# Softmax weights of group A and of pairs 0 and 1 turned by VectorE blocks and a DMA round trip instead of TensorE transposes

**Profiler page.** One profiled execution on the slowest core, in us unless ns is written; L12 is line 12 of the kernel. 1 busy time (PEld: TensorE's weight loads), 2 busy tenths in 40 slices (PEclk: granted clock), 3 DMA queues, 4 the chain that ended last, 5 costly groups with the idle time before them and its releaser, 6 DMA issues.

```text
span 168.2 us, 3130 instructions; the slowest of 8 cores (167.1 to 168.2 us)
## 1 busy us (share of the span) xinstructions
PE 164.5 (98%) x1219; PEld 143.0 (85%) x1219; DVE 117.1 (70%) x205; ACT 98.7 (59%) x176; POOL 38.8 (23%) x33
## 2 busy tenths in 40 slices
PE   7999999999999999999999999999999999999993
PEld 7999999999999898788888588776687888798893
DVE  0567768979799896998995844985944810896512
ACT  3489978900691854939674369776385422964300
POOL 3930000029800001928304404622300000000000
PEclk9999999999999999999999999999999999999999
DMA  6899899990008158048178879998370198930012
GB/s 142 209 287 314 208 281 323 289 360 31 8 1 208 40 181 300 23 148 310 49 262 239 239 103 224 216 370 199 57 221 6 5 226 178 311 157 4 0 66 64
DMA packets 11791, 28.84 MB, mean 171 GB/s; under 512 B 1176, under 2 KB 3712, under 8 KB 10496
## 3 DMA queue, kind: packets, MB, share of 16 engines
q1 hardware_dynamic: 11776, 28.64, 59.4%
HBM read 28.07 MB, written 0.56 MB: 170 GB/s over the span
## 4 chain that ended last, share of the span: by engine, by line
PE 98%; DVE 0%; issue 0%; POOL 0%; POOLq 0%
PE ps L1148 28%; PE ps L1089 16%; PE ps L1091 16%; PE ps L1090 16%; PE ps L1085 8%; PE ps L1286 4%; PE ps L1214 3%; PE ps L1166 3%; PE ps L1313 3%; PE ps L1245 1%; PE ps L1264 1%; DVE o_sb L1080 0%; PE ps L1326 0%; PE ps L1332 0%; PE ps L1198 0%
## 5 line engine op out<-in xcount | busy, mean ns | idle before, releaser
L815 DVE TENSOR_TENSOR w_lo<-w_raw,w_hi 128x1024 fp32r<-128x1024 f32 (+1 forms) x28 | 37.5, 1368 | 13.9 <-ACT w_hi L525 13.9
L525 ACT CAST w_hi<-w_raw 128x1024 fp32r<-128x1024 f32 (+1 forms) x28 | 26.5, 986 | 14.7 <-DVE x_sq L809 7.6
L1148 PE MATMUL ps<-kf_hi,hT_hi 128*128 128x256 f32 (+1 forms) x128 | 34.3, 287 | 0.0
L1148 PE MATMUL ps<-kf_hi,hT_lo 128*128 128x256 f32 (+1 forms) x128 | 34.0, 283 | 0.0
L1148 PE MATMUL ps<-kf_lo,hT_hi 128*128 128x256 f32 (+1 forms) x128 | 33.8, 282 | 0.0
L1089 PE MATMUL ps<-w_hi,hT_hi 128*128 128x512 f32 x64 | 25.8, 402 | 0.0
L1091 PE MATMUL ps<-w_hi,hT_lo 128*128 128x512 f32 x64 | 25.0, 390 | 0.0
L1090 PE MATMUL ps<-w_lo,hT_hi 128*128 128x512 f32 x64 | 25.0, 390 | 0.0
L1148 PEld LDWEIGHTS ps<-kf_hi,hT_hi 128*128 128x128 f32 x128 | 23.6, 193 | 0.0
L1148 PEld LDWEIGHTS ps<-kf_hi,hT_lo 128*128 128x128 f32 x128 | 23.2, 188 | 0.0
L1148 PEld LDWEIGHTS ps<-kf_lo,hT_hi 128*128 128x128 f32 x128 | 23.1, 188 | 0.0
(11 more groups left out here) (173 smaller groups left out, 304.0 us busy)
## 6 DMA issues: line engine op xcount, KB each, us to landing
w_raw<-w_main_in SPq DMA_DIRECT2D x10, 1024.0 KB, 8.2
xs<-xT_in SPq DMA_DIRECT2D x15, 256.0 KB, 6.9
kf_raw<-w_kf_in SPq DMA_DIRECT2D x8, 260.0 KB, 8.2
spare_lo<-c_rows_dram SPq DMA_DIRECT2D x8, 256.0 KB, 8.1
w_raw<-w_out_in SPq DMA_DIRECT2D x2, 1024.0 KB, 8.0
last_raw<-w_out_in SPq DMA_DIRECT2D x2, 1024.0 KB, 13.7
kv_raw<-xqT_in SPq DMA_DIRECT2D x2, 512.0 KB, 15.2
w_raw<-w_sm_in SPq DMA_DIRECT2D x2, 512.0 KB, 5.5
```

The lines of the kernel that those rows point to most:

```text
L525: nc.scalar.copy(w_hi[SLOT[chunk]][:, ks, 0:c], raw_of(chunk)[:, ks, 0:c]).then_inc(s_whi, 1)
L815: nc.vector.tensor_tensor(w_lo[s][:, ks, 0:c], raw_of(chunk)[:, ks, 0:c], f32(w_hi[s][:, ks, 0:c]), ALU.subtract).then_inc(s_wlo, 1)
L1148: mm = nc.tensor.matmul(dst, (hT_hi, hT_hi, hT_lo)[term][:, t, k, :], (kf_hi, kf_lo, kf_hi)[term][:, k, cols_k], start=(k == 0 and term == ...
```

**Timings so far.**

| | before |
|---|---|
| median of 3 runs | 169.86 us (169.72 to 169.87) |
| profiled execution, time | 169.99 us |
| its span, slowest core | 168.2 us |
| TensorE matmul busy | 164.5 us (98%) |
| VectorE busy | 117.1 us (70%) |
| ScalarE busy | 98.7 us (59%) |
| GpSimd busy | 38.8 us (23%) |
| DMA | 28.84 MB, mean 171 GB/s |

**Computes.**

```python
h = rms_norm(x, norm_gain)                          # x: (1, 1024, 1024) float32
qa, ka, va, ga, qb, kb, vb, gb, fb = jnp.split(h @ w_in, SPLITS, axis=-1)
# group A: 8 heads of 64, 2 key heads; query chunk c reads key chunks c-1 and c
s = qa @ ka.T / 8 + t5_bias                         # heads normed; 64 queries x 128 keys
m = max(s.max(-1), sink); p = exp(s - m); ya = p / (p.sum(-1) + exp(sink - m)) @ va
# group B: 8 heads of 64, causal over all 1024 keys, c = cumsum(log_sigmoid(fb + b_forget))
s = qb @ kb.T / 8 + c_t - c_s                       # masked where s > t
yb = softmax(s) @ vb
y = concat(ya * silu(ga), yb * silu(gb))
out = x + y @ w_out                                 # 1024 x 1024
```

**Change tried.** The weights of group A and of pairs 0 and 1 are transposed in 32x32 blocks by VectorE, stored to a DRAM tensor and loaded back with the blocks in their places; the weighing reads them through access patterns of 32 columns. Pairs 2 and 3 are turned by TensorE as before. The query transposes QA are moved into the middle of V3, the order of the lists of ScalarE, VectorE, TensorE and SyncE changes, the value projections use other PSUM banks, and the weights of WO0 get semaphores of their own.

```diff
@@ -44,6 +44,9 @@
 EPS = 1e-6
 BIG = 1e30
 HALF = 512
+BLOCK = 32
+BY_DRAM = 2
+PAIR_KEYS = HALF + SEQ
 
 HOLD = 5
 WARM_UPS = 12
@@ -64,9 +67,8 @@
 KEY_TILES = NORMED[:8]
 
 TURNS = [(n, "dve" if n in ("K1", "K3", "KA", "K5", "K7") else "act") for n in TURNED_FIRST] + [
-    ("L0", "act"), ("H0", "dve"), ("J0", "act"), ("A0", "act"), ("A1", "dve"),
-    ("L1", "act"), ("H1", "dve"), ("J1", "act"), ("gate_a", "act"),
-    ("L2", "act"), ("H2", "dve"), ("J2", "act"), ("L3", "act"), ("H3", "dve"), ("J3", "act"), ("gate_b", "act")]
+    turn for p in range(BY_DRAM, NP) for turn in [("gate_a", "act")][:p == NP - 1] + [
+        (f"L{p}", "act"), (f"H{p}", "dve"), (f"J{p}", "act")]] + [("gate_b", "act")]
 
 LOW, HIGH, REV = 0, 1, 2
 NX = NT + 3
@@ -83,7 +85,8 @@
 LOW_BANK = 3
 HIGH_BANK = 4
 TURN_BANKS = (7, 1, 5)
-V_BANKS = (0, 6)
+PV_BANKS = (0, 6)
+V_BANKS = (6, 0, 0, 1, 0, 0, 0, 1)
 
 Y_PARTS = [slice(0, 4), slice(4, 6), slice(6, 8)]
 
...
@@ -124,8 +127,11 @@
         kv_raw = place("kv_raw", [P, 2, NK, P], F32, r_kv + 8192)
         rev_hi, rev_lo = (place(f"rev_{n}", [P, NK, P], F32R, r_rev + o) for n, o in (("hi", 0), ("lo", 4096)))
         kv_hi, kv_lo = (place(f"kv_{n}", [P, 2, NK, P], F32R, r_kv + o) for n, o in (("hi", 0), ("lo", 8192)))
-        prob_high = [place(f"prob_high{i}", [P, 2, HALF], F32, r_kv + 4096 * i) for i in range(2)]
-        prob_low = [place(f"prob_low{i}", [P, 1, HALF], F32, r_kv + 8192 + 2048 * i) for i in range(2)]
+        prob_high = place("prob_high", [P, 2, HALF], F32, r_kv)
+        prob_low = place("prob_low", [P, 1, HALF], F32, r_kv + 10240)
+        blocks_b = place("blocks_b", [P, 4, 12, BLOCK], F32, r_kv + 4096)
+        prob_high3 = place("prob_high3", [P, 2, HALF], F32, r_kv + 4096)
+        prob_low3 = place("prob_low3", [P, 1, HALF], F32, r_kv + 8192)
         prob_a = place("prob_a", [P, NP, 2, P], F32, r_kv + 12288)
         x_res, o_sb = (place(n, [P, 2, HALF], F32, r_kv + o) for n, o in (("x_res", 0), ("o_sb", 4096)))
         y_T = place("y_T", [P, 2, NP, P], F32, r_kv + 12288)
...
+        blocks_a = place("blocks_a", [P, 4, 2 * NP, BLOCK], F32, r_n)
         kn = place("kn", [P, HALF], F32, r_n + 4096)
         c_rows = place("c_rows", [NH * NT, P], F32, r_n + 6144)
         gate_a = place("gate_a", [P, WID], F32, r_n + 6144)[:, :]
...
@@ -306,13 +321,33 @@
             return spare_lo[:, p % 2, :, :] if u else spare_hi[:, p % 2, 1:2, :]
 
         def pT_b(p, u):
-            return spare_lo[:, 2 + p, :, :] if u else spare_hi[:, 2 + p, 1:2, :]
-
-        def pT_tile(p, u, k):
-            return pT_b(p, u)[:, k // 4, k % 4 * P:(k % 4 + 1) * P]
+            return (spare_lo[:, 2 + p, :, :] if u else spare_hi[:, 2 + p, 1:2, :]).rearrange("p b c -> p (b c)")
+
+        def pT_tile(p, u, k, r):
+            if p >= BY_DRAM:
+                return pT_b(p, u)[:, k * P:(k + 1) * P][:, seat(r, u, p)]
+            half = ((u + p) % 2 == 1) != (r == 1)
+            return pT_b(p, u).rearrange("p (g k q) -> p g k q", g=4, q=BLOCK)[:, 2 * half:2 * half + 2, k, :]
 
         def prob_b(p, u):
-            return (prob_high if u else prob_low)[p % 2]
+            if p > BY_DRAM:
+                return prob_high3 if u else prob_low3
+            return prob_high if u else prob_low
+
+        def store_blocks(eng, blocks, i):
+            tiles = blocks.shape[2]
+            run = tiles * BLOCK
+            for g in range(4):
+                dst = bass.AP(tensor=turned_dram.tensor, offset=P * PAIR_KEYS * i + g * run,
+                              ap=[[4 * run, BLOCK], [4 * run * BLOCK, 4], [1, run]])
+                eng.dma_start(dst, blocks[g * BLOCK:(g + 1) * BLOCK].rearrange("p j k q -> p j (k q)")).then_inc(
+                    s_blocks[i], 16)
+
+        def load_turned(eng, dst, i, first_tile, tiles, run, done):
+            eng.wait_ge(s_blocks[i], 64)
+            src = bass.AP(tensor=turned_dram.tensor, offset=P * PAIR_KEYS * i + first_tile * BLOCK,
+                          ap=[[4 * run, P], [run, 4], [1, tiles * BLOCK]])
+            eng.dma_start(dst, src).then_inc(done, 16)
 
         def score_bank(p, u):
             if u == 0:
...
@@ -361,8 +396,6 @@
                     ks = slice(4 * half, 4 * half + 4)
                     if chunk == "SM":
                         sp.dma_start(w_raw[:, ks, 0:2 * KV], w_sm[:, ks, :]).then_inc(s_w[half], 16)
-                    elif chunk == "WO0":
-                        sp.dma_start(w_raw[:, ks, :], w_out[:, ks, 0:HALF]).then_inc(s_w[half], 16)
                     else:
                         m = ["V", "QB", "QA", "GA", "GB"].index(chunk)
                         sp.dma_start(w_raw[:, ks, :], w_main[m, :, ks, :]).then_inc(s_w[half], 16)
@@ -413,17 +446,49 @@
                 for u in range(2):
                     window = bass.AP(tensor=toep_dram.tensor, offset=r * TOEP, ap=[[1, CHUNK], [2 * TOEP, NP], [1, P]])
                     sp.dma_start(prob_a[seat(r, u), :, u, :], window).then_inc(s_spread, 16)
+            def store_b(p):
+                sp.wait_ge(s_tr, unit_no(p, 1))
+                store_blocks(sp, blocks_b[:, :, :, :], p)
+
+            def store_a():
+                sp.wait_ge(s_tra, 1)
+                store_blocks(sp, blocks_a[:, :, :, :], BY_DRAM)
+
+            def load_a():
+                load_turned(sp, pT_a[:, :, :, :, :].rearrange("p g j u q -> p g (j u q)"), BY_DRAM, 0, 2 * NP,
+                            2 * NP * BLOCK, s_turned[2 * BY_DRAM])
+
+            def load_b(p):
+                sp.wait_ge(s_proj, proj_no(f"V{p + 2}"))
+                for u in range(2):
+                    load_turned(sp, pT_b(p, u).rearrange("p (g r) -> p g r", g=4), p, 4 * u, 4 + 4 * u, PAIR_KEYS // 4,
+                                s_turned[2 * p + u])
+
+            def load_out(b, half):
+                ks = slice(4 * half, 4 * half + 4)
+                if b == 0:
+                    sp.wait_ge(s_wlo, split_no("GB", 2 * half + 1))
+                    sp.dma_start(w_raw[:, ks, :], w_out[:, ks, 0:HALF]).then_inc(s_w0[half], 16)
+                else:
+                    sp.wait_ge(s_S, unit_no(3, 1))
+                    sp.dma_start(last_raw[:, ks, :], w_out[:, ks, HALF:DM]).then_inc(s_last[half], 16)
+
             load_c(1)
+            load_w("GB", [0])
             load_c(2)
-            load_w("GB")
+            store_b(0)
+            load_w("GB", [1])
+            store_a()
             load_c(3)
-            load_w("WO0")
-
-            sp.wait_ge(s_S, unit_no(3, 1))
-            for half in range(2):
-                ks = slice(4 * half, 4 * half + 4)
-                sp.dma_start(last_raw[:, ks, :], w_out[:, ks, HALF:DM]).then_inc(s_last[half], 16)
-            sp.wait_ge(s_T, turned_no("J2"))
+            store_b(1)
+            load_a()
+            load_b(0)
+            load_out(0, 0)
+            load_b(1)
+            load_out(0, 1)
+            load_out(1, 0)
+            load_out(1, 1)
+            sp.wait_ge(s_T, turned_no("J3"))
             sp.dma_start(x_res[:, :, :], x_tok.rearrange("p (b c) -> p b c", b=2)).then_inc(s_res, 16)
             for i, (b, cols_o) in enumerate(O_PIECES):
                 sp.wait_ge(s_osb, i + 1)
...
@@ -619,22 +690,17 @@
                 nc.scalar.activation(pr, pr, ACT.Exp, scale=-1.0, bias=mx_b[:, m:m + 1],
                                      accum_out=den_b[:, m:m + 1]).then_inc(s_E, 1)
 
-            def store_low(p):
-                act.wait_ge(s_T, turned_no(f"L{p}"))
-                nc.scalar.copy(pT_b(p, 0)[:, 0, :], ps[:, turned_bank(f"L{p}"), :]).then_inc(s_Ta, 1)
-
-            def store_last(p):
-                act.wait_ge(s_T, turned_no(f"J{p}"))
-                nc.scalar.copy(pT_b(p, 1)[:, 1, :], ps[:, turned_bank(f"J{p}"), :]).then_inc(s_Ta, 1)
-
-            def store_probs_a():
-                act.wait_ge(s_T, turned_no("A0"))
-                act.wait_ge(s_cum, 1)
-                nc.scalar.copy(pT_a[:, :, 0, :], turned("A0")).then_inc(s_Ta, 1)
-
             def store_gate_T(i):
                 act.wait_ge(s_T, turned_no(("gate_a", "gate_b")[i]))
                 nc.scalar.copy(gate_T[i], turned(("gate_a", "gate_b")[i])).then_inc(s_Ta, 1)
+
+            def store_low(p):
+                act.wait_ge(s_T, turned_no(f"L{p}"))
+                nc.scalar.copy(pT_b(p, 0), ps[:, turned_bank(f"L{p}"), :]).then_inc(s_Ta, 1)
+
+            def store_last(p):
+                act.wait_ge(s_T, turned_no(f"J{p}"))
+                nc.scalar.copy(pT_b(p, 1)[:, HALF:2 * HALF], ps[:, turned_bank(f"J{p}"), :]).then_inc(s_Ta, 1)
 
             def store_y_hi(part):
                 if part == 0:
@@ -716,37 +782,34 @@
             exp_scores(0, 0)
             exp_scores(0, 1)
             store_turned("QA")
-            store_low(0)
             split_hi("GA", [3])
             store_v(3)
-            store_last(0)
             exp_a()
             nc.scalar.preload_act_table_set("exp_and_others")
             tanh_gate(0, gate_a)
```

(166 more changed lines are left out.)

**Effect.** The edit saved 0.65% of the run time.

The changed kernel takes 168.91 us (median of 20 runs, 168.15 to 170.03) against 170.12 us for the kernel before beside it: a ratio of 0.9935, 95% interval 0.9919 to 0.9952. It is faster by 1.2 us. The forecast was a gain of 3.3 us, and 168.91 us lies above the range of 165.5 to 168.2 us.

The account below looks back on a forecast made before the run. The prediction took TensorE, busy 98%, to bound the kernel: 169.86 us less 3.7 for removed transposes, plus 0.1 for moved query transposes and 0.3 for stall, gives 166.56 us, or 166.6, with a range of 165.5 to 168.2 us.

Parts of the forecast that it names:

- TensorE bounds the kernel: Whole kernel: TensorE is busy 98% of the span; only matmul work taken off it or a new wait moves the time.
- the transposes taken off are worth 3.7 us: TensorE, pairs 0 and 1 and group A: 32 transposes of 128x128 removed save 3.7 us, all on the path.
- the moved query transposes: Query transposes inside the third values product: 0.1 us allowed for the extra change of operand kind on TensorE.
- VectorE's results would stay ahead: VectorE, 70% busy, should stay ahead of the scores needing its results, since a whole projection lies between two score stages.
- the DMA round trips are asked for only at the weighings, far later: Block transposes' trips through DRAM: their results are needed only at the weighings, far later; no time was charged for them.
- VectorE's own work: Five block transposes on VectorE, 4,096 elements a lane in all: estimated at 4.9 us, less three evictions that go.
- Stall in the tail: Gate and first output product: TensorE arrives 3.7 us earlier, weights and splits move less; slack 1.9 us, 0.3 us stall allowed.
- The late weights that the forecast feared: WO0 weights, loaded behind the last GB split, and VectorE's splits of them before the gate don't move as much as TensorE.

**Why the prediction missed its range though the transposes were worth what it said.**

**That TensorE bounds the kernel: right.** TensorE was 98% of the chain before, and taking work off it made the kernel faster, 168.91 us against 170.12 us (ratio 0.9935, interval 0.9919 to 0.9952).

**That the transposes taken off are worth 3.7 us, less 0.1 us for the moved query transposes: right.** From pair 0's scores to the first output product TensorE took 60.9 us before. Without its new waits the changed kernel would take 57.27 us, an estimate added up from the traces: 41.52 us outside the two stretches that vary, 13.62 us for the first (from the fifth values product to the weighing of group A) at its shortest, and 2.13 us for the second (from the turn of the gate to the first output product) as before. That is 3.6 us less. The quickest core in any trace, with the store issued earlier, took 57.44 us. With TensorE at a mean granted clock of 0.83 the same program took 186.32 us against 190.08 us, 3.8 us less. That bears out the sign and rough size only, since the same work takes longer there (66.3 us for this part of the kernel, without a wait).

**The step that failed: that VectorE's results would stay ahead, and that the DMA round trips are asked for only at the weighings, far later.** VectorE's own work was sized well: the five block transposes took 5.1 us on core 0, forecast 4.9. But the outgoing half of the round trip has an earlier customer. VectorE itself waits for pair 0's store, because pair 1's 32x32 blocks go into the same tile. On core 0 the store was issued from 100.45 us and landed at 116.2 us, and VectorE stood 4.2 to 5.9 us on the eight cores. A little under 4 us of that is slack; beyond it, pair 2's bias, exps and evictions come late and TensorE waits. On the slowest core the first stretch took 15.36 us instead of 13.62: 1.74 us lost. With the store issued ahead of 1.8 MB of weights and bias rows, its four issues landed in 3.1 to 5.9 us instead of 11.3 to 13.9, none of four full-clock cores waited for it, and all took 13.61 or 13.62 us. That shows this cause.

**Stall in the tail, put at 0.3 us for late weights of the first output product and a late gate: right that something is lost there, wrong here in cause and size.** On core 0 the gate was scaled at 148.66 us (147.97 + 0.69) and turned at 149.62, so it held. TensorE stood inside the last weighing instead, 0.5 to 1.1 us on six of eight cores, waiting for no semaphore, each time ahead of the same matmul (after 8 of the last 32). It resumed 2.3 to 2.7 us after the start of the quarter microsecond in which a piece of code began to come in. From the view of DMA in the quarter microsecond from 149.5, core 0:

```profile
q1 hardware_dynamic: 21, 0.05, 47.9%
q8 instruction: 1, 0.02, 23.8%
```

The windows of core 0 show that this is when the data transfers ease (columns from PE on: busy us of each engine, granted clock, DMA share, GB/s):

```profile
148.00:149.00 1.00, 1.00 (x42) 1.00 (x38) 0.66 (x1) 1.00 (x2) 0.00 (x0) 1.00 0.98 389
149.00:150.00 1.00, 1.00 (x27) 0.93 (x24) 0.97 (x1) 0.94 (x1) 0.00 (x0) 1.00 0.72 281
150.00:151.00 1.00, 1.00 (x27) 0.82 (x25) 1.00 (x2) 0.59 (x1) 0.00 (x0) 1.00 0.28 107
151.00:152.00 1.00, 0.20 (x8) 0.08 (x4) 0.72 (x2) 0.25 (x1) 0.00 (x0) 1.00 0.09 29
```

On core 7 they ease at 147 and the piece comes then, 3.5 us into the weighing: no gap. Counted from the weighing's start, in this trace and in a later one of the same program, code at 3.2 to 3.5 us gave no gap, at 3.7 to 3.9 it gave 0.3 to 0.5 us, at 4.1 to 4.4 about 0.8, at 4.5 1.10, and at 4.9 us 1.62 us. Even without a gap the last weighing took 0.2 us longer than before the change. The kernel before had its pieces 0.8 to 1.7 us and 4.6 to 6.5 us into the weighing, and no gap. Only its core 2, with the latest of these first pieces and the slowest span, 168.2 us, needed 0.3 us more than others for 32 matmuls (1.10 us elsewhere):

```profile
150.59 1.41 PE L1286 MATMUL ps<-spare_lo,spare_hi 128*64 128x64 f32 x32
```

The Trainium skill, "Advanced Engine Details and Errata", section "ISA Cache", has code in lines of 256 instructions of which only two are held; by that, taking 32 transposes out of TensorE's list moves every later border. The trace agrees in that 140 further instructions moved the pieces. That the gap is a wait for code rests on these times and on the fixed place of the gap; no trace at full clock has it gone with the pieces moved. The stretch from the gate's turn to the first output product lost 1.02 us on the slowest core (3.15 us against 2.13), where the forecast had 0.3.

**The main cause of the outcome** is thus two new waits of TensorE: on the slowest core 1.74 us behind the late store and 1.02 us in the last weighing. On that core pair 0's scores to the first output product went from 60.82 to 60.03 us, 0.79 us less where 3.55 us would have been saved without the waits (3.55 - 1.74 - 1.02 = 0.79), and its span from 167.9 to 167.0 us. The fastest core lost only 0.4 us and gained 2.8. The metric takes the slowest of eight, and the spans, 167.1 to 168.2 us before, now spread over 164.5 to 167.0. From slowest to slowest, 168.2 to 167.0, that is the 1.2 us measured.

**The late weights that the forecast feared stand right behind the first wait.** With the store issued earlier, two of four full-clock cores stood for the gate, and reached its turn 0.7 and 0.2 us late. In the changed kernel's trace core 0 turned the gate only 0.96 us after it was scaled. Had TensorE come 1.74 us earlier there, and the gate as late, it would have stood for up to 0.8 us (an estimate from these two figures). So the 1.74 us can't all be counted as time that a better place for the store would give back.

**Still open** is the time that mending each wait would give at full clock. The changed kernel's full-clock cores took 165.5 us on average beside these: with a second block tile 165.4, with the store issued earlier 165.0, with the code shifted 164.8, with the second tile and the residual loaded late 164.6 (six spans each for the last two). With the second tile and the shifted code together two of six cores took 167.2 and 169.1 us, unexplained. The trace shows where the time is; no timed run at full clock shows it coming back.

**What to carry to other kernels.**

When a step leaves an engine for a round trip through memory, ask who waits for the outgoing half: a single staging tile makes the next producer a customer of the store's landing, and the landing depends on the weights around it in the queue (13.9 us here, 4.7 us for the quickest of the eight issues of that form on that core). Removing one wait can uncover the next one (here the late gate), so read the slack of the steps behind it before counting the gain. Where an engine was busy 98% and each of its waits was hidden by little, check every core, since the slowest one is timed and transfers land differently on each. Where many short matmuls run in a row, look whether a piece of code comes in late: here the gaps fit that, and instructions added far ahead moved the pieces.

**What the runs showed of the hardware that was not expected.**

- Pieces of code come in by DMA during the kernel, and one came late while the data queue was full: 3.2 to 4.9 us into the weighing, as the data transfers eased on each core of the changed kernel's trace. TensorE went on 2.3 to 2.7 us after it began. The kernel's code came in 9 such transfers, 0.15 MB:

```profile
q8 instruction: 9, 0.15, 0.4%
```

- With the mean granted clock at 0.83 the change was worth 3.8 us, at full clock 1.2 us.

- VectorE's block transposes took 1.20 to 1.25 us for 1,024 elements a lane, about as long as the bias on the same tile, 1.22 us. The Trainium skill, "VectorE: DVE Perf Modes", section "The three transpose paths", has VectorE transpose in 32x32 blocks only, which is why the other half of the work here was a DMA's.
